# Sample states of an SSD and mLSTM layer: updates in two banks, waits bank by bank, the denominator in one go

### What is the reference?

```python
# SSD: state (32 heads x 64) x 128 for each sample
y = y + jnp.einsum('btgn,bgepn,btge->btgep', Cc, S, jnp.exp(cum))
tail = jnp.exp(cum[:, -1:] - cum) * dtc
S = S * jnp.exp(cum[:, -1])[..., None, None] + jnp.einsum('bsgn,bsge,bsgep->bgepn', Bc, tail, xc)
# mLSTM: C is 8 heads x 128 x 256, n is 8 heads x 128 for each sample
num = jnp.einsum('btsh,bshv->bthv', W, vc) + wi[..., None] * jnp.einsum('bthd,bhdv->bthv', qc, Cp)
den = jnp.sum(W, axis=2) + wi * jnp.einsum('bthd,bhd->bth', qc, npv)
h = num / jnp.maximum(jnp.abs(den), jnp.exp(-m_t))[..., None]
C_new = dec[..., None, None] * Cp + jnp.einsum('bsh,bshd,bshv->bhdv', sc, kc, vc)
n_new = dec[..., None] * npv + jnp.einsum('bsh,bshd->bhd', sc, kc)
```

### Which lines change?

In the SSD stage each of the two banks of an update has its own event: TensorE waits for the addition of one bank before it writes that bank again, and VectorE adds 512 columns at a time. In the mLSTM stage the updates alternate between banks 7 and 6, and an update waits for the addition two before it instead of the one just before it. Bank 6 becomes free for that, since the carried part of the samples' denominator is no longer summed over the 16 samples: VectorE multiplies the queries of all samples with their decayed normalisers at once (`qn9`, fp32, in the third state buffer), eight fp32 one-column products with a column of ones add them to the denominator, and VectorE copies it to `den9`.

```diff
--- before.py
+++ after.py
@@ -243,7 +243,7 @@
         gw = sb("gw", [128, KC, 48], BF16)
         halo_s = sb("halo_s", [128, 20, 16, 3]); pcv = sb("pcv", [128, 20, 3]); pff = sb("pff", [128, 88, 2])
         nst = sb("nst", [128, 8]); nsf = sb("nsf", [128, 8]); nsc = sb("nsc", [128, 2, 8], BF16)
-        nall = sb("nall", [128, 16, 8]); nnew = sb("nnew", [128, 16, 8]); nscs = sb("nscs", [128, 16, 8], BF16)
+        nall = sb("nall", [128, 16, 8]); nnew = sb("nnew", [128, 16, 8]); den9 = sb("den9", [128, 8])
         mall = sb("mall", [8, 16]); mnew = sb("mnew", [8, 16])
         mrow = sb("mrow", [128, 8])[:, :]; ssqS = sb("ssqS", [128, 16]); ssqM = sb("ssqM", [128, 10, 8])
         rden = sb("rden", [128, 4, 8]); rsm = sb("rsm", [128, 2])
@@ -389,6 +389,7 @@
         qm = [vb(R3 + 36928 + 4608 + 2048 * i, 1024).rearrange("p (h t) -> p h t", h=8) for i in range(2)]
         CSb1 = f4(2048)
         CSb = [f4(2048), CSb1, CSb2]
+        qn9 = CSb2[:, 0:1024]
         ks = [vb(SB0 + 4096, 1024), vb(SB0 + 10240, 1024)]
         assert o_[0] <= END, (o_[0], END)
         o_[0] = ml_base
@@ -748,18 +749,17 @@
                     for b in range(2):
                         m = e.matmul(bank(2 + 2 * hf + b)[:, :], lhsT=Cm[q % 2][:, hf, :], rhs=Sbs[hf][:, b * 512:b * 512 + 512], start=q == 0, stop=q == 15)
                     m.then_inc(s_pe, pe("yis", q, hf))
-                    if (q, hf) != (0, 0):
-                        e.wait_ge(s_dve, at["sadd", q if hf else q - 1, 1 - hf])
-                    else:
+                    if (q, hf) == (0, 0):
                         e.wait_ge(s_act, at["B_tok", 9])
                         e.wait_ge(s_act, at["x_tok", 9, 1])
                         e.wait_ge(s_dve, at["xtail", 9])
                     for b in range(2):
-                        m = e.matmul(bank(6 + b)[:, :], lhsT=Bm[q % 2][:, hf * 128:hf * 128 + 128], rhs=xtail[:, hf * 1024 + b * 512:hf * 1024 + b * 512 + 512],
-                                     start=True, stop=True)
-                    m.then_inc(s_pe, pe("sus", q, hf))
-
-            e.wait_ge(s_dve, at["sadd", 15, 1])
+                        if (q, hf) != (0, 0):
+                            e.wait_ge(s_dve, at["sadd", q if hf else q - 1, 1 - hf, b])
+                        e.matmul(bank(6 + b)[:, :], lhsT=Bm[q % 2][:, hf * 128:hf * 128 + 128], rhs=xtail[:, hf * 1024 + b * 512:hf * 1024 + b * 512 + 512],
+                                 start=True, stop=True).then_inc(s_pe, pe("sus", q, hf, b))
+
+            e.wait_ge(s_dve, at["sadd", 15, 1, 1])
             e.wait_ge(s_dve, at["yi_ev", 9, 1])
             e.wait_ge(s_act, at["z_ev", 39])
             for st in QKV_STEPS:
@@ -910,6 +910,10 @@
                         e.matmul(bank(2 + h // 2)[:, (h % 2) * 256:(h % 2) * 256 + 256], lhsT=WT[0][:, h * 128:(h + 1) * 128], rhs=v_c[1][:, h * 256:(h + 1) * 256],
                                  start=h % 2 == 0, stop=False)
                         e.matmul(bank(6)[:, h:h + 1], lhsT=WT[0][:, h * 128:(h + 1) * 128], rhs=onesb, start=h == 0, stop=False)
+                    e.wait_ge(s_dve, at["qn9"])
+                    for h in range(8):
+                        m = e.matmul(bank(6)[:, h:h + 1], lhsT=qn9[:, h * 128:(h + 1) * 128], rhs=onesf[:, 0:1], start=False, stop=h == 7)
+                    m.then_inc(s_pe, pe("den9s"))
                 elif st[0] == "ms":
                     q, i = st[1:]
                     hf = i // 2
@@ -918,17 +922,18 @@
                     if i % 2 == 0:
                         e.wait_ge(s_act, at["Cscs", q, hf])
                         for h in range(4 * hf, 4 * hf + 4):
-                            e.matmul(bank(2 + h // 2)[:, (h % 2) * 256:(h % 2) * 256 + 256], lhsT=qm[q % 2][:, h, :], rhs=Csc[hf][:, (h % 4) * 256:(h % 4) * 256 + 256],
-                                     start=False, stop=q == 15 and h % 2 == 1)
-                            m = e.matmul(bank(6)[:, h:h + 1], lhsT=qm[q % 2][:, h, :], rhs=nscs[:, q, h:h + 1], start=False, stop=q == 15 and h == 7)
+                            m = e.matmul(bank(2 + h // 2)[:, (h % 2) * 256:(h % 2) * 256 + 256], lhsT=qm[q % 2][:, h, :], rhs=Csc[hf][:, (h % 4) * 256:(h % 4) * 256 + 256],
+                                         start=False, stop=q == 15 and h % 2 == 1)
                         m.then_inc(s_pe, pe("nums", q, hf))
-                    if (q, i) != (0, 0):
-                        e.wait_ge(s_dve, at["cadd", q if i else q - 1, i - 1 if i else 3])
+                    if 4 * q + i >= 2:
+                        e.wait_ge(s_dve, at["cadd", (4 * q + i - 2) // 4, (i - 2) % 4])
+                    elif i:
+                        e.wait_ge(s_dve, at["den9"])
                     else:
                         e.wait_ge(s_dve, at["nupd", 9])
                     for j in range(2):
                         h = 2 * i + j
-                        m = e.matmul(bank(7)[:, j * 256:j * 256 + 256], lhsT=ks[q % 2][:, h * 128:(h + 1) * 128], rhs=v_c[1][:, h * 256:(h + 1) * 256], start=True, stop=True)
+                        m = e.matmul(bank(7 - i % 2)[:, j * 256:j * 256 + 256], lhsT=ks[q % 2][:, h * 128:(h + 1) * 128], rhs=v_c[1][:, h * 256:(h + 1) * 256], start=True, stop=True)
                     m.then_inc(s_pe, pe("cus", q, i))
 
             e.wait_ge(s_act, at["o_ev", 39])
...
@@ -1715,10 +1720,11 @@
                     tt(h64(v), h64(v), decs[:, q, 16 * hf:16 * hf + 16].unsqueeze(2).to_broadcast([128, 16, 64]), ALU.mult, "sdec", q, hf)
                 elif st[0] == "ss":
                     q, hf = st[1:]
-                    v = SS[q % 3][:, hf * 1024:hf * 1024 + 1024]
-                    e.wait_ge(s_pe, at["sus", q, hf])
                     e.wait_ge(s_dve, at["sdec", q, hf])
-                    tt(v, v, bank(6, 2), ALU.add, "sadd", q, hf)
+                    for b in range(2):
+                        v = SS[q % 3][:, hf * 1024 + b * 512:hf * 1024 + b * 512 + 512]
+                        e.wait_ge(s_pe, at["sus", q, hf, b])
+                        tt(v, v, bank(6 + b), ALU.add, "sadd", q, hf, b)
                 elif st[0] == "sye":
                     e.wait_ge(s_pe, at["yis", 15, 1])
                     e.wait_ge(s_SSo[2], at["SS_out", 14])
@@ -1832,9 +1838,12 @@
                         e.memset(qm[i], 0.0).then_inc(s_dve, dve())
                     tt(nnew[:, :, :], nall[:, :, :], decms.rearrange("p h s -> p s h"), ALU.mult)
                     own()
-                    copy(nscs[:, :, :], nnew[:, :, :])
+                    tt(qn9.rearrange("p (h s t) -> p h s t", h=8, t=8), qc[1].rearrange("p h (s t) -> p h s t", t=8),
+                       nnew.rearrange("p s h -> p h s").unsqueeze(3).to_broadcast([128, 8, 16, 8]), ALU.mult, "qn9")
                     own()
                     tt(nnew[:, :, :], nnew[:, :, :], nupd[:, :].rearrange("p (h s) -> p s h", h=8), ALU.add, "nnew")
+                    e.wait_ge(s_pe, at["den9s"])
+                    copy(den9[:], bank(6)[:, 0:8], "den9")
                 elif st[0] == "mp" and st[2] == 0:
                     q, r = st[1], st[1] % 2
                     if q >= 2:
@@ -1851,13 +1860,13 @@
                     for j in range(2):
                         h = 2 * i + j
                         v = CSb[q % 3][:, h * 256:h * 256 + 256]
-                        stt(v, v, decms[:, h, q:q + 1], bank(7)[:, j * 256:j * 256 + 256], ALU.mult, ALU.add, "cadd", q, i)
+                        stt(v, v, decms[:, h, q:q + 1], bank(7 - i % 2)[:, j * 256:j * 256 + 256], ALU.mult, ALU.add, "cadd", q, i)
 
 
             def head_den(c, hf):
 
                 L = LT[c]
-                dn, ad, t_ = bank(6)[0:L, 4 * hf:4 * hf + 4], rden[0:L, 1, 4 * hf:4 * hf + 4], rden[0:L, 2, 4 * hf:4 * hf + 4]
+                dn, ad, t_ = (den9 if c == 9 else bank(6))[0:L, 4 * hf:4 * hf + 4], rden[0:L, 1, 4 * hf:4 * hf + 4], rden[0:L, 2, 4 * hf:4 * hf + 4]
                 stt(ad, dn, -1.0, thr[0:L, c, 4 * hf:4 * hf + 4], ALU.mult, ALU.max)
                 own()
                 tt(ad, ad, dn, ALU.max)
...
@@ -2113,6 +2122,8 @@
                 elif st[0] == "ms" and st[2] % 2:
                     q = st[1]
                     if st[2] == 1:
+                        if q == 0:
+                            e.wait_ge(s_pe, at["den9s"])
                         if q < 14:
                             C_load(q + 2)
                     else:
```

More of the change, by code:

```diff
@@ L1706, in dve_prog @@
                         if q >= 2:
-                            e.wait_ge(s_pe, at["sus", q - 2, 1])
+                            e.wait_ge(s_pe, at["sus", q - 2, 1, 1])
                             e.memset(Cm[r][:, :, 8 * (q - 2):8 * (q - 2) + 8], 0.0).then_inc(s_dve, dve())
@@ L2050, in sp_prog @@
                     else:
-                        e.wait_ge(s_dve, at["sadd", q, 1])
+                        e.wait_ge(s_dve, at["sadd", q, 1, 1])
                         e.dma_start(out=s_ssd[q], in_=SS[q % 3]).then_inc(s_SSo[q % 3], n_SSo[q % 3]("SS_out", q))
```

(2 more changed lines are left out.)

### What does the profiler show before the change?

One profiled execution on the slowest core, in us unless ns is written; L12 is line 12 of the kernel. 1 busy time (PEld: TensorE's weight loads), 2 busy tenths in 40 slices (PEclk: granted clock), 3 DMA queues, 4 the chain that ended last, 5 costly groups with the idle time before them and its releaser, 6 DMA issues.

```text
span 2926.8 us, 44882 instructions; the slowest of 8 cores (2897.1 to 2926.8 us)
## 1 busy us (share of the span) xinstructions
PE 2637.6 (90%) x16837; PEld 1522.8 (52%) x16837; DVE 1468.3 (50%) x1925; ACT 965.2 (33%) x1935; POOL 154.6 (5%) x298
## 2 busy tenths in 40 slices
PE   6899999998788899788778799999999999899995
PEld 6455555554355566454445545455555555466663
DVE  5564567543356655443355533566666666411113
ACT  2362346432255555243434422322322322200000
POOL 0000000000000000000000000000000000000000
PEclk9899999999899999898889999999999999999997
DMA  8473464378944434579897757544443443245444
GB/s 196 88 171 58 113 138 94 65 199 220 237 118 93 94 81 107 136 204 220 232 216 194 182 156 196 122 72 71 75 70 69 71 74 64 65 90 105 89 85 148
DMA packets 124843, 371.47 MB, mean 127 GB/s; under 512 B 32804, under 2 KB 49836, under 8 KB 112446
## 3 DMA queue, kind: packets, MB, share of 16 engines
q0 software_dynamic: 42048, 152.37, 31.0%
q1 hardware_dynamic: 71926, 197.31, 21.7%
q10 hardware_dynamic: 10656, 18.91, 2.5%
HBM read 426.43 MB, written 94.46 MB: 178 GB/s over the span
## 4 chain that ended last, share of the span: by engine, by line
PE 68%; DMA 14%; DVE 9%; issue 4%; ACT 3%; SPq 2%; DVEq 0%; ACTq 0%; POOL 0%; POOLq 0%
PE ps L509 34%; PE ps L1045 12%; PE ps L520 9%; DVE arena L1426 4%; DVE arena L1429 4%; DMA s_C<-arena 4%; DMA s_ssd<-arena 4%; PE ps L778 3%; PE ps L948 2%; PE ps L617 2%; DMA arena<-st_ssd 1%; DMA arena<-vsp 1%; DMA arena<-xpre 1%; DMA arena<-st_C 1%; SPq L2098 1%
## 5 line engine op out<-in xcount | busy, mean ns | idle before, releaser
L509 PE MATMUL ps<-arena 128*128 128x512 bf16 (+3 forms) x6816 | 1129.7, 326 | 1.5 <-ACT arena L1375 1.5
L509 PEld LDWEIGHTS ps<-arena 128*128 128x128 bf16 x6816 | 571.7, 98 | 546.0 <-issue 10.3
L1429 DVE SCALAR_TENSOR_TENSOR arena<-arena,pps 128x1184 f32<-128x1184 f32 (+5 forms) x309 | 436.7, 1417 | 242.3 <-ACT arena L1398 81.8
L520 PE MATMUL ps<-arena 128*114 128x512 bf16 (+2 forms) x2208 | 528.8, 392 | 3.8 <-ACT halo_s L1186 2.0
L1426 DVE TENSOR_TENSOR arena<-arena 114x456 bf16<-114x456 f32 (+17 forms) x398 | 358.1, 920 | 296.8 <-ACT arena L1237 115.8
L520 PEld LDWEIGHTS ps<-arena 128*114 128x114 bf16 (+2 forms) x2208 | 288.9, 134 | 193.1 <-issue 29.1
L1426 DVE TENSOR_TENSOR arena<-arena,ps 128x384 f32<-128x384 f32 (+4 forms) x185 | 158.1, 869 | 393.3 <-PE ps L1045 262.2
L1045 PE MATMUL ps<-arena 128*128 128x384 bf16 x2112 | 344.7, 327 | 8.2 <-DVE arena L1426 8.2
L1426 DVE TENSOR_TENSOR arena<-ps,arena 128x1026 f32<-128x1026 f32 (+8 forms) x256 | 198.2, 804 | 204.3 <-PE ps L509 69.5
L1997 POOL DMA_DIRECT2D arena<-wu x290 | 153.0, 528 | 2711.0 <-PE ps L509 1057.0
L1045 PEld LDWEIGHTS ps<-arena 128*128 128x128 bf16 x2112 | 207.0, 98 | 145.9 <-issue 9.9
(11 more groups left out here) (239 smaller groups left out, 1936.3 us busy)
## 6 DMA issues: line engine op xcount, KB each, us to landing
arena<-wu POOLq DMA_DIRECT2D x290, 512.0 KB, 5.5
arena<-st_ssd SPq DMA_DIRECT2D x16, 1024.0 KB, 7.7
s_ssd<-arena SPq DMA_DIRECT2D x16, 1024.0 KB, 11.3
arena<-st_C SPq DMA_DIRECT2D x16, 1024.0 KB, 7.9
s_C<-arena SPq DMA_DIRECT2D x16, 1024.0 KB, 11.4
arena<-xres SPq DMA_DIRECT2D x16, 577.0 KB, 9.4
h1s<-arena SPq DMA_DIRECT2D x16, 577.0 KB, 8.6
arena<-h1s SPq DMA_DIRECT2D x16, 577.0 KB, 6.7
```

The costliest lines, as they stand in the source:

```text
L509: m = e.matmul(bank(b0 + si)[:, 0:n], lhsT=w[:, kc * 128:kc * 128 + 128], rhs=src[:, kc, o:o + n], start=kc == 0, stop=kc == KC - 1)
L520: m = e.matmul(out[0:L, :], lhsT=src[:, kc, off:off + L], rhs=w[:, (kc % 4) * 512:(kc % 4) * 512 + 512], start=kc == 0, stop=kc == KC - 1)
L1429: return e.scalar_tensor_tensor(out=out, in0=a, scalar=s, in1=b, op0=op0, op1=op1).then_inc(s_dve, dve(*ev))
```

### What were the times without the change?

| | us |
|---|---|
| median of 3 runs | 2930.9 |
| lowest, highest | 2927.24, 2938.51 |
| the profiled execution, its own time | 2928.34 |
| span of the profiled core (core 5, the slowest) | 2926.8 |
| spans of the 8 cores | 2897.1 to 2926.8 |

### What did the forecast say?

The prediction took the two state stages to be bound mostly by DMA. A gain of 8 us less 4.5 us at the mLSTM start gave about 4 us less, 2927, taken lower to 2925 us, range 2904 to 2937.

### Faster or slower?

About level: a run takes 0.20% more time than it did.

The changed kernel took 2936.77 us in the median of 20 runs, the kernel before 2930.80 us in 20 runs made beside them. The ratio is 1.0020, with a 95% interval of 1.0011 to 1.0029: slower by about 6 us (3 to 8). Executions in which the cores of one die ran at a lower granted clock (one of the 20 after, at 3132.97 us) enter no ratio and no mean of spans. The profiled execution took 2940.49 us; the span of its slowest core (core 3) is 2938.9 us, those of the eight cores 2896.8 to 2938.9.

What follows compares the result with a forecast made beforehand.

Steps and rivals of the forecast that it cites:

- The bound of the stages: SSD and mLSTM state stages: mostly DMA, sixteen 1 MB states through three buffers; SyncE waits 154.7 and 150.1 us for stores.
- The waits that go: TensorE's waits for the state sum: mLSTM's 22.3 us nearly all removed, SSD's 13.0 us cut by at most 5 us.
- What of them stays as a gain: Of about 30 us off TensorE's sequence, 5 us of the mLSTM's and 3 us of the SSD's stay.
- The 128 one-column products that went: mLSTM stage: they lengthen a pair of products from 0.11 to 0.13 us, so removing them saves 3 us.
- The claim that the waits come only in the catch-up after a late state: Both stages: TensorE's sum waits come in catch-up after a late load, so the next states come no sooner.
- What comes at the start: Before the first mLSTM state: TensorE waits for qn9, then eight fp32 products at most 0.27 us each; some 4.5 us.
- Whether a late start is absorbed by the ring: mLSTM states: the first state's store starts the ring of transfers later, so the 4.5 us counted in full.
- The strongest other way: Late sums cause late loads; two banks shorten each ring turn, most of 30 us returns: 2900 us; over 0.5% faster 0.18.

### Why was the prediction wrong?

Forecast were 2925 us, about 4 us less by the sum, as 8 us of gain against 4.5 us of cost. The kernel became 0.2% slower, 6 us with an interval of 3 to 8. The measured 2936.77 us lies inside the range of 2904 to 2937, at its very edge, and the sign is wrong. Two terms of that sum failed, the gain that was to stay and the cost of the start. The main cause of the slower kernel is the start of the mLSTM states: from the first product of the within part to the first product with a carried state took 5.1 us on every core before and 12.0 us in the mean after, since TensorE now stands in front of the denominator's product. With the carried part of the denominator left out and all else of the change kept, that stretch was 4.8 us and the kernel level with before (0.9997, interval 0.9983 to 1.0010); with that part in it, and only its buffer moved (and VectorE's product made in two halves), the ratio was 1.0021 (1.0007 to 1.0036) on the same chip. So it costs 0.24%, about 7 us; by the spans averaged over eight cores it costs 8.2 us (95% interval 5 to 12), and the start was 8.1 us longer. In the changed kernel the start's 6.9 us are 2.6 of waiting, 2.7 of fp32 products and 2.1 of a projection tile behind them at a lower clock, less 0.4 that TensorE had waited there before. All the rest of the change brings about 3.5 us by the same spans (1 to 6), where 8 were forecast.

**The bound of the stages: right.** That the two stages stream states through three buffers and end on DMA was read from the chain of waits and from SyncE's 150 us of waiting for stores (the longest of eight cores; 136.8 in their mean). With each new mLSTM state stored in 256 of 2048 columns, the kernel before was 25 us faster in one run (2909.13 beside 2934.28), and the mLSTM states took 169.2 us in place of 196.7.

**The waits that go: right in size.** TensorE's waits for the mLSTM sum were to vanish nearly; they fell from 19.95 to 5.6 us in the mean of eight cores.

**What of them stays as a gain: too high, 5 us of mLSTM and 3 us of SSD.** The waits for the scaled state rose from 12.5 to 26.3 us, so of the 14.4 us removed 13.8 came back as waiting for the next state, and ScalarE's waits for the load of a state went from 36.7 to 76.9 us. SyncE's waits for the stores that free a buffer rose too, from 136.8 to 150.5 us. The mLSTM states became 3.9 us shorter, and 1.3 us of it was given back at the end, where the last sums are waited for before the output projection (1.5 us before, 2.8 after). The 128 one-column products that went are 26 ns each by their spacing in the trace of before (a pair took 0.135 us, a state product alone 0.109), 3.3 us; so the 3.9 us are about what their removal alone would give, but no run removed them alone. The Trainium skill, "TensorE: Matmul & The Clock Gate", section "Wait — 56ns, not 53.3ns?", puts the least spacing of matmuls at about 25 ns however few the columns; the trace agrees with 26 ns. For SSD, where 13.0 us of waiting on the slowest core (10.05 in the mean) were to shrink by 5, 3 us were credited; in the kernel before with the SSD part alone the wait fell by 2.4 us in the mean, and the SSD states took 189.4 us for 188.1, the whole 1.0009 (0.9992 to 1.0026). Nothing of the 3 us is seen; in the changed kernel the SSD states were 0.8 us shorter.

**The claim that the waits come only in the catch-up after a late state: wrong.** With the stores cut to an eighth and late states all but gone (at most 1.7 us of waiting for a scaled state), 13.6 us of waiting for the sum were still there. Most of them sit where two updates follow each other in the list of steps. The conclusion drawn from it, that little would be gained, held for the other reason: what is waited for next is a transfer.

**What comes at the start: too low, 4.5 us for 6.9, and the missing term is the clock.** The wait for VectorE's product was foreseen to end 2.6 us after the within part, and is 2.62 us. The eight fp32 products were set at 2.2 us, and on four cores, where they still ran mostly at full clock, they took 2.1 to 2.2 us, each weight load 192 ns in the median, where bf16 loads take 96. On one core, where the clock fell earlier among them, they took 2.6 us. On three cores they ran at 1.2 GHz from the start, with loads of 333 ns, and took 3.5 us; the mean of the eight is 2.7. That the size fits at full clock has some luck in it: the 0.27 us taken for a product was the duration of one matmul in the trace, and a product is two, which overlap. (The Trainium skill, "TensorE: Matmul & The Clock Gate", section "Weight-path perf modes — Fast Weight Load (FWL) and DoubleRow", keeps the fast weight load for types other than fp32 and measures about a factor of 2 by it; the trace agrees, 192 against 96 ns at full clock.) And the tile half behind the wait took 3.64 us on all eight cores before and 5.0 to 6.5 us after, 5.75 in the mean, 2.1 us more. Added up, 2.6 + 2.7 + 2.1 = 7.4 us, less what TensorE had waited there already (0.4 us for the first scaled state). With the products in bf16 the tile half was as slow in the mean (5.76 us; 3.64 on the one core where the clock didn't fall) and the start 9.6 us, so the fp32 products account for 2.4 us and the wait with its clock for the other 4.5. With neither the wait nor the products the clock fell on no core, and the tile half took 3.64 us on all eight.

**Whether a late start is absorbed by the ring:** the prediction let it count in full, and that was right within the noise. The mean spans of the kernels with and without the carried part differ by 8.2 us (5 to 12), behind starts of 12.9 and 4.8 us. The states took 192.8 us behind the changed kernel's start of 12.0 and 192.7 behind the one of 4.8; 190.7 behind the one of 12.9, so 2 us of absorption can't be excluded by single executions.

**Not foreseen, and harmless:** the third state's load was issued at once with the first two and is now held for 20.6 us, as `qn9` lies in its buffer. Held by 18.4 us in the kernel before, it cost nothing (0.9997, interval 0.9982 to 1.0011); released in the changed kernel, it gave nothing.

**The strongest other way,** that two banks shorten each turn of the ring by most of 30 us, to 2900 us, didn't come: the mLSTM states became 3.9 us shorter, and SyncE waits 150.5 us for stores after, 136.8 before, in the mean of eight cores.

What stays open: of the 6 us, the mLSTM stage explains 4.3 by the profiled executions. The rest is inside the interval (3 to 8) and the spread of one execution.

### What carries over to other kernels?

A wait that TensorE makes in a stage bound by transfers is no gain waiting to be taken: ask what it will wait for next, and credit only the work that leaves its sequence. A one-time wait put into the sequence of the engine that everything follows costs its full length and, where it lets the clock fall, the slow work behind it; look in the list of steps for a place where the operand is long ready, or let the projection tile go ahead of the wait (neither was run here). Such a cost is the length of the wait, plus what the granted clock does to the tile behind it, read from a place in the trace where the engine waited as long. And compare a kernel's waits as means of all cores: the slowest core's 150.1 and 149.0 us of waiting for stores hid a rise from 136.8 to 150.5.

### What did the hardware show?

- A wait of 2.62 us, behind eight products of 256 columns and eight of one at a granted clock of 1.00, was followed by the granted clock at 0.50 (1.2 GHz) on seven of eight cores with the bf16 products, and on one not at all (1.00 throughout): the same wait cost between 0 and 2.8 us behind it (3.64 against 5.3 to 6.4 us for 16 matmuls of 512 columns). In the changed kernel all eight tile halves were slow, 5.0 to 6.5 us. The fall is not tied to the wait's end: it began between 1.4 us before it and 1.6 us behind it.
- A one-column fp32 product with a 128 x 128 operand is two matmuls, each with its own weight load: 192 ns in the median on five cores, 333 ns on the three that were at 1.2 GHz. Eight such products took 2.1 to 3.5 us, eight bf16 ones 0.35 us.
- Removing 14.4 us of TensorE's waits while the transfers stayed as they were moved 13.8 us of them to the next wait.
